# A weight stream transferred in rows of 4 KB instead of 8 KB

**Profiler page.** One profiled execution on the slowest core, in us unless ns is written; L12 is line 12 of the kernel. 1 busy time (PEld: TensorE's weight loads), 2 busy tenths in 40 slices (PEclk: granted clock), 3 DMA queues, 4 the chain that ended last, 5 costly groups with the idle time before them and its releaser, 6 DMA issues.

```text
span 389.9 us, 3113 instructions; the slowest of 8 cores (384.4 to 389.9 us)
## 1 busy us (share of the span) xinstructions
PE 247.8 (64%) x969; PEld 96.7 (25%) x969; DVE 223.8 (57%) x470; ACT 105.8 (27%) x292; POOL 87.3 (22%) x92
## 2 busy tenths in 40 slices
PE   0729589999870974895527456456664466576874
PEld 0629585434310222453101001011000110000111
DVE  2779727918699313080499666984338734444352
ACT  1342212104300021141406232062321622223333
POOL 4024020000000000007114544226332162323400
PEclk9999877869995888699555856858555585555897
DMA  7999999999889999999999999999999999999991
GB/s 188 312 372 330 307 367 325 343 339 326 288 278 323 345 345 338 348 349 349 344 315 326 341 339 346 345 327 346 349 329 324 334 340 334 340 345 343 342 355 67
DMA packets 18134, 126.77 MB, mean 325 GB/s; under 512 B 2035, under 2 KB 2307, under 8 KB 3523
## 3 DMA queue, kind: packets, MB, share of 16 engines
q0 software_dynamic: 9648, 67.11, 50.6%
q1 hardware_dynamic: 8290, 59.30, 45.3%
q10 hardware_dynamic: 180, 0.16, 0.1%
HBM read 126.31 MB, written 0.26 MB: 325 GB/s over the span
## 4 chain that ended last, share of the span: by engine, by line
DMA 42%; PE 25%; DVE 22%; ACT 5%; issue 2%; POOL 2%; SPq 0%; POOLq 0%; DVEq 0%
DMA raw<-in_expert_uv,eidx 29%; PE bank L867 22%; DVE mod L595 10%; DMA ring<-in_wstream 8%; DMA raw<-in_expert_uv,last_idx 4%; DVE raw L844 3%; PE bank L917 2%; POOL raw L406 1%; ACT wd L560 1%; ACT L552 1%; ACT L538 1%; ACT wg L556 1%; DVE xw L646 1%; DVE cand L815 1%; DVE cand L812 1%
## 5 line engine op out<-in xcount | busy, mean ns | idle before, releaser
L867 PE MATMUL bank<-raw,wd 128*64 128x512 f32 x256 | 106.7, 947 | 82.6 <-ACT wd L560 79.8
L844 DVE SCALAR_TENSOR_TENSOR raw<-raw,xn2d 128x1024 f32<-128x1024 f32 x64 | 77.8, 1225 | 85.7 <-DMA raw<-in_expert_uv,eidx 83.1
L406 POOL DMA_INDIRECT raw<-in_expert_uv,eidx x61 | 67.0, 1098 | 234.2 <-DVE eidx L819 121.2
L595 DVE SCALAR_TENSOR_TENSOR mod<-ring,csm,mod 128x512 f32<-128x512 f32 x96 | 73.0, 760 | 8.8 <-DMA mod<-in_b_ada 3.8
L867 PEld LDWEIGHTS bank<-raw,wd 128*64 128x64 f32 x256 | 19.3, 189 | 167.0 <-ACT wd L560 154.2
L552 ACT ACTIVATE gel<-actv 128x1 f32<-128x1 f32 x64 | 12.9, 201 | 127.5 <-DVE raw L844 127.5
L867 PE MATMUL bank<-ring,xw 128*64 128x512 f32 (+1 forms) x80 | 26.9, 698 | 0.0
L560 ACT ACTIVATE wd<-keep,wg 128x64 f32<-128x64 f32 x64 | 22.2, 348 | 2.1
L556 ACT ACTIVATE wg<-gate,gel 128x1 f32<-128x1 f32 x64 | 18.8, 294 | 2.1
L867 PE MATMUL bank<-ring,xn2T 128*64 128x256 f32 x128 | 17.6, 436 | 0.7 <-ACT xn2T L520 0.7
L917 PE MATMUL bank<-latw,xa 128*128 128x160 f32 x64 | 12.3, 354 | 4.8 <-ACT xa L449 4.8
(11 more groups left out here) (192 smaller groups left out, 268.3 us busy)
## 6 DMA issues: line engine op xcount, KB each, us to landing
ring<-in_wstream SPq DMA_DIRECT2D x50, 1024.0 KB, 16.9
latw<-in_lat_w SPq DMA_DIRECT2D x2, 832.0 KB, 25.4
tab<-in_tab SPq DMA_DIRECT2D x1, 1571.5 KB, 36.3
xa<-in_xa SPq DMA_DIRECT2D x1, 1536.0 KB, 20.5
key_sb<-in_keys SPq DMA_DIRECT2D x1, 1024.0 KB, 19.2
raw<-in_expert_uv,eidx POOLq DMA_INDIRECT x61, 19.9
xa<-in_xa SPq DMA_DIRECT2D x1, 512.0 KB, 10.3
wkT<-in_k_upT SPq DMA_DIRECT2D x1, 256.0 KB, 34.5
```

The costliest lines, as they stand in the source:

```text
L406: nc.gpsimd.indirect_dma_start(raw[:, n % NB].rearrange("p a d -> p (a d)"), None, expert_uv, index).then_inc(s_got[n % NB], 16)
L595: last = v.scalar_tensor_tensor(m, ring[:, ring_slot("A", i), k, :], csm[:, 2, 4 * kh + k:4 * kh + k + 1], m, ALU.mult, ALU.add)
L844: v.scalar_tensor_tensor(raw[:, n % NB, 0, :], raw[:, n % NB, 0, :], 1.0, xn2d[:].rearrange("p e n -> p (e n)"), ALU.mult, ALU.mult, accum ...
L867: return nc.tensor.matmul(o, l, r, start=bool(first), stop=bool(last))
```

**Timings so far.**

| | before |
|---|---|
| timed runs | 397.56 us (396.17 to 397.66, 3 runs) |
| span of the profiled execution, slowest core | 389.9 us (cores 384.4 to 389.9) |
| bytes moved by that core | 126.77 MB, mean 325 GB/s |
| DMA packets of that core | 18,134 |
| TensorE busy | 247.8 us (64%) |
| VectorE busy | 223.8 us (57%) |
| ScalarE busy | 105.8 us (27%) |
| GpSimd busy | 87.3 us (22%) |

**Computes.**

```python
def reference(x, c, w_ada, b_ada, ...):
    mod = jax.nn.silu(c) @ w_ada[l] + b_ada[l]             # w_ada: 1024 x 6144
    shift1, scale1, gate1, shift2, scale2, gate2 = jnp.split(mod[:, None, :], N_MOD, axis=-1)
    xn = rmsnorm(h, g_pre1[l]) * (1.0 + scale1) + shift1
    proj = xn @ w_in[l]                                    # pool channels, latents, two gates
    x_pool, q_lat, kv_lat, k_rope, gate_a, gate_b = jnp.split(proj, split_at, axis=-1)
    y_pool = multiscale_pool(x_pool, w_pool_group[l], pool_scale[l]) @ w_pool_o[l]
    y_mla = latent_attention(...) @ w_mla_o[l]
    merged = jax.nn.sigmoid(gate_a) * y_pool + jax.nn.sigmoid(gate_b) * y_mla
    h = h + gate1 * rmsnorm(merged @ w_out[l], g_post1[l])
    xn2 = rmsnorm(h, g_pre2[l]) * (1.0 + scale2) + shift2
    y2 = peer(xn2, w_query[l], sub_keys1[l], sub_keys2[l], expert_u[l], expert_v[l])
    h = h + gate2 * rmsnorm(y2, g_post2[l])

# peer(): per token 8 heads pick 16 of 16,384 experts each; every picked expert's row of
# expert_u (1024) is dotted with xn2, and its row of expert_v (1024) is added with that weight
```

**Change tried.** Two pieces of 4 KB for every row of 8 KB.

In memory, each partition's 8 KB of a block becomes two pieces of 4,096 bytes, each with 256 bytes of padding behind it. A block's size in memory is unchanged, and so is what lies in SBUF after the transfer. The transfer's description has three dimensions (partition, piece, element) instead of one run of 8 KB per partition.

```diff
 BLOCK = 4 * HALF
-GAP = 128
+PIECE = BLOCK // 2
+GAP = 64
...
-                sp.dma_start(ring[:, j % RING, :, :], wstream[j, :, 0:BLOCK].rearrange("p (k n) -> p k n", k=4)
-                             ).then_inc(s_ring[j % RING], 16)
+                sp.dma_start(ring[:, j % RING, :, :].rearrange("p (i k) n -> p i (k n)", i=2), wstream[j, :, :, 0:PIECE]).then_inc(s_ring[j % RING], 16)
...
-        placed = np.zeros((len(STREAM), P, BLOCK + GAP), f)
+        placed = np.zeros((len(STREAM), P, 2, PIECE + GAP), f)
         for j, (kind, i) in enumerate(STREAM):
-            placed[j, :, 0:BLOCK] = (modulation if kind == "A" else weights)[i]
+            placed[j, :, :, 0:PIECE] = (modulation if kind == "A" else weights)[i].reshape(P, 2, PIECE)
         return placed
```

**Predicted.** The prediction took data movement to bound the kernel at the weight stream. With no bytes removed, 0% stretch and queue sharing well under 1 us, its terms summed to 0 us, 397.6 us; it gave 397.8 us, range 394.5 to 402.5.

**After the run.** Run time went up by 1.3%.

| | before | changed | ratio, 95% interval |
|---|---|---|---|
| device time, median of 6 runs each | 396.79 us (395.61 to 397.66) | 401.51 us (400.56 to 402.44) | 1.0128 [1.0111, 1.0145] |
| the same pair on another chip | 391.63 us | 395.06 us | 1.0087 [1.0059, 1.0114] |
| DMA packets, slowest core | 18,134 | 24,533 | |

The kernel became slower, by 4.7 us in the first comparison and by 3.4 us in a later one on another chip. Here are the lines of the changed kernel that answer to the earlier trace rows: the page's DMA queues, with packets, MB and the time that the packets took as a share of 16 engines' span.

The account below looks back on a forecast made before the run.

Parts of the forecast that it names:

- a rival, a slower stream: Weight stream: 4 KB pieces 4,352 bytes apart move 3% slower on full queues, costing 4.5 us; chance of slower 0.26.
- What bounds the kernel: At the weight stream: data movement bounds it, and most of any stretch of about 150 us of transfer reaches the end.
- What the change adds: Weight stream on q1: 6,400 packets of 8 KB become 12,800 of 4 KB; q1 goes from 8,290 to about 14,700.
- What a packet costs: Weight stream: 4 KB packets stretch it by 0%, read from the last gathers' 348 GB/s in 374 to 378 us.
- The sharing of the queues: Stream and gathers, which start at about 176 us, hardly overlap; different sharing between queues is worth well under 1 us.
- faster and slower memory access by the finer gaps: Weight stream: finer gaps could spread memory accesses better, about 394 us (faster, 0.2), or slow rows 3%, 402 us (slower, 0.26).

Follow-up runs that it names:

- the three kernels with 4 KB packets on other chips: Against the kernel before: 8 KB rows in memory with 4 KB pieces in SBUF, 1.0068; 4 KB rows at pitch 4,608 bytes, 1.0097; changed kernel, later comparison, 1.0087.

**Why the prediction was partly right: the range held, the forecast of no change did not.**

**The measured outcome and its cause.** Splitting each 8 KB row of the stream into two 4 KB rows made the kernel slower by 1.28% in one comparison (396.79 to 401.51 us) and by 0.87% in another (391.63 to 395.06 us), because each DMA packet has a roughly fixed cost of its own, and twice as many packets carry the same bytes through engines that are full. With the 4 KB packets alone, at the old memory addresses, the kernel took 394.4 instead of 391.5 us (ratio 1.0068 [1.0043, 1.0093]). With the change of padding alone, at 8 KB packets, it took the same time (1.0003). With rows of 2 KB, so three times the additional packets, the loss was about three times as large, 10.7 us (ratio 1.026). What inside the path of a packet takes the time is not shown.

**The forecast against the measurement.** The prediction added up to no change and gave 397.8 us with a range of 394.5 to 402.5 us. The measured 401.51 us lies in the range only because the range was drawn wide enough for a rival, a slower stream that would give 402 us.

**What bounds the kernel: right.** The prediction said that the DMA engines bound it and that a slower stream would mostly reach the end. In 120 to 160 us, with only the stream running, the share of the DMA engines was 1.00 before and 0.99 to 1.00 after, and the rate of the slowest core fell from 343 to 330 GB/s, and to 335 in a second trace of the changed kernel. In the later comparison the eight cores moved on average 322.8 GB/s over the first 176 us where the kernel before moved 330.9. That is 8.1 GB/s x 176 us = 1.4 MB still to come, 4.2 us at 339 GB/s, of which 3.4 us show in the time. (The trace of before is of another chip, so this is a rough sum.)

**What the change adds: right.** It was counted as 6,400 packets more, and q1 went from 8,290 to 14,690 packets.

**What a packet costs: the step that failed.** The prediction took the cost as 0%. Its only evidence was a window of 4 us at the kernel's end (374 to 378 us), in which the last gathers fetch 4 KB rows: one core moved 348 GB/s there, against 336 with 8 KB rows. The same window over all cores of that execution tells why it could not decide. These are core 2, with two windows just ahead of it, and then core 3:

```profile
358.00:362.00 4.00, 2.79 (x6) 0.59 (x8) 1.23 (x2) 1.04 (x4) 1.81 (x3) 0.50 1.00 352
...
370.00:374.00 4.00, 2.79 (x10) 0.69 (x10) 1.31 (x3) 1.19 (x4) 0.00 (x0) 1.00 1.01 330
374.00:378.00 4.00, 3.32 (x10) 0.79 (x8) 2.82 (x5) 1.55 (x6) 0.00 (x0) 1.00 0.96 348
...
374.00:378.00 4.00, 1.76 (x8) 0.33 (x8) 1.24 (x2) 1.42 (x5) 0.00 (x0) 1.00 0.49 183
```

Core 3 was already running dry at a share of 0.49, and the mean of the eight was 305 GB/s at 0.87. The core that the prediction looked at was last, beside neighbours that moved less and less. The effect is 1.8% of the rate (340.3 to 333.4-334.6 GB/s), while neighbouring short windows of that one core, at shares of 0.97 to 1.01, scatter from 330 to 352 GB/s. So the window could not show an effect of this size, and its absence there was taken for a zero.

**The size.** Per 1 MB block (1.049 MB), 340.3 GB/s is 3.08 us and 334.2 GB/s (the mean of the three kernels with 4 KB packets on other chips) is 3.14 us. That is 56 ns more for 8 more packets on each of 16 engines, 7 ns a packet; with 2 KB rows it is 3.29 us, 212 ns for 24 more packets, 9 ns a packet. Against 8 KB rows traced on the same chip (339.8 GB/s, with 256 instead of 512 bytes of padding) it is 6 and 9 ns. The device times give the same without any trace: on one chip the 6,400 packets cost 2.9 and 4.2 us, so 7 and 11 ns of each of 16 engines, and the 19,200 packets 10.7 us, 9 ns. The time that packets took, summed over the engines, rose by 66 us in the later comparison (10 ns a packet) and by 205 us with 2 KB rows (11 ns). The page of the profile rounds its shares to 0.1%, so the first of these is good to about 1 ns either way.
The prediction's rival was a stream 3% slower that costs 4.5 us. It had the slower stream and its way to the end right, also that the kernel's short tail would not show it, and somewhat too large a rate loss: measured in the later comparison were about 2% (340.3 to 333.4 GB/s) and 3.4 us. In the first one it was 4.7 us; the 3.6% between its two traces (340.3 to 328.2 GB/s) is too much, since the trace of before is probably of a faster execution than the timed ones. The distance of 4,352 bytes between the pieces, which the rival named with it, was not the cause.
The Trainium skill's page "DMA: Bandwidth & Descriptors", section "Why small descriptors are slow (HBM only)", names a fixed overhead of about 3 cycles for each packet. By the 850 MHz of its section "Where 436 GB/s comes from" this would be, as an estimate, 3.5 ns a packet. These runs agree that there is a cost for each packet; at 6 to 11 ns it is about two to three times that.

**The sharing of the queues: no loss seen.** The prediction held that stream and gathers hardly overlap, so that their sharing of the engines is worth well under 1 us. No run isolates this, but the rates leave nothing there to explain. From 176 to 240 us, where the gathers take over, the cores' mean rate was 336.5 GB/s before and 336.6 to 338.6 with 4 KB packets on other chips, and from 240 to 360 us 337.9 against 337.6 to 338.6.

**The issuing engine was not the main cause.** SyncE's issue of a block grew from 0.33 to 0.69 us (median). With a second, 16-byte transfer issued behind every block, its issue time was 0.63 us at unchanged 8 KB packets, and the kernel took 391.85 against 392.17 us. That run repeats the typical issue and not the longest ones, of 5.9 to 6.2 us with 4 KB packets against 2.3 to 3.6 us with 8 KB. The longest stand in the first 45 us, and from 10 us on the engines' share is 0.99 or more there, so they left no gap. In the first 10 us, where the queue fills, the cores moved on average 197 to 208 GB/s with 4 KB packets on other chips and 211 to 219 with 8 KB. The widest distance is 0.2 MB, about 0.7 us of the loss, and no run tells whether it comes from the issues or from the packets.

**The memory layout was not the cause.** The prediction held faster and slower memory access by the finer gaps possible. With all 4 KB pieces at multiples of 512 bytes, the ratio was 1.0097 [1.0065, 1.0128], as with the 256-byte gaps (1.0087). That the pieces no longer lie side by side may add a little: at the old addresses the 4 KB packets cost 2.9 us and with 512-byte gaps 4.2 us on the same chip, with intervals that overlap.

**What stays open.** In the first comparison the loss was 1.28% and in the later one 0.87%; the intervals [1.0111, 1.0145] and [1.0059, 1.0114] barely touch. On the chip of the first comparison both kernels were slower than on the other, by 5.2 us before the change (396.79 against 391.63) and by 6.5 us after it (401.51 against 395.06). In the first trace of the changed kernel even the gathers, whose packets did not change, ran at 334 GB/s, where every other kernel that issued its blocks whole ran at 337 to 339. So something common to all transfers was slower there. What it was, was not tested. Nor was it tested whether GpSimd's gathers pay the same cost per packet as SyncE's transfers.

**What to carry to other kernels.**

When the DMA engines are full, count packets as well as bytes: here each additional one took 6 to 11 ns of its engine, so 8 KB rows moved about 2% more bytes per second than 4 KB rows and about 7% more than 2 KB rows. The sign of it is a DMA share that stays at 1.00 while the GB/s fall. A zero read from a short window at the end of a kernel, on the one core that is last, is no evidence against an effect of 2%: take a long window, over all cores, in the steady part, and ask what spread it has before calling it the same.

**What the runs showed of the hardware beyond that.**

Blocks that were issued as two transfers of 64 partitions each, with 8 KB packets and the same bytes, ran at 231 GB/s (mean of the cores, 60 to 100 and 120 to 160 us) instead of 340, with the engines' share at 1.02, and the kernel took 468.24 instead of 391.63 us. The Trainium skill's page "SBUF — State Buffer", section "Door 1: The DMA port swizzle (why `[64,N]` ≈ `[32,N]`)", says that partitions 0 to 63 reach only half of the 16 ports through which DMA enters SBUF. The low rate at full engines is consistent with this, though the two halves together cover all partitions; no run varied the choice of partitions, so the cause is not shown here. A kernel that splits a transfer to get half of it sooner should measure first what a split over partitions costs; a split along the row, which makes more and smaller packets, was not run in two issues either.
